# Four more chunks of each input projection from split rows and weights, and 14 taps of the long convolution on ScalarE and GpSimd

## What was changed

- The four gelu chunks of each layer are computed by `project` instead of `project_fp32`, so the GpSimd half of the splitting covers 13 quarters a layer and not nine. Their rows are already divided by the root mean square, and ScalarE applies the gelu to the PSUM bank directly; VectorE's four evacuations are gone.
- Of the 31 taps of the first chunk of the long convolution, VectorE keeps 17. For the other 14 ScalarE makes the products (`tap_product`, four buffers) and GpSimd adds them up in SBUF: six right after the GLU, and one ahead of each of eight quarters. VectorE adds the sum at the end.
- GpSimd copies the convolution states, which VectorE did, and issues its two stores of the states after the quarters.

```diff
--- before.py
+++ after.py
@@ -133,7 +133,7 @@
 DENSE_Q = PRE_MOE * QUARTERS
 
 WO_FP32 = 3
-N_NORMED = 3 * CA
+N_NORMED = N_ZAB
 NORMED_FROM = [_b["zab"] + N_ZAB - N_NORMED for _b in BASE]
 FP32_Q = [N_ZC + N_ZAB - N_NORMED, KP * KD // QBLOCKS + WO_FP32] * DEPTH
 FP32_FROM = [_q for _b in BASE for _q in (NEED[_b["zc"]] - 1, NEED[_b["zab"] + N_ZAB - 1])]
@@ -152,6 +152,10 @@
     return sum(s < q for s in SPLIT_Q)
 
 
+TAPS_AT_CHUNK = (4, 2, 0)
+TAPS_AHEAD_OF = {n: 1 for n in range(4, 12)}
+POOL_TAPS = sum(TAPS_AT_CHUNK) + sum(TAPS_AHEAD_OF.values())
+VECTOR_TAPS = (TAPS_C - POOL_TAPS, TAPS_C, TAPS_C)
 POOL_LOW = [range(splits(NEED[c] - 1), splits(NEED[c] - 1 + N_NORMED)) for c in NORMED_FROM]
 
 
...
@@ -333,6 +338,9 @@
 
             return ring[:, q // QUARTERS % RING, q % QUARTERS * (QBLOCKS * P):(q % QUARTERS + 1) * (QBLOCKS * P)]
 
+        def tap_product(n):
+            return ycat[:, 4 + n % 4, 0:SEQ]
+
         def halves(tile):
 
             return tile.rearrange("p (k n) -> p k n", n=512)
...
@@ -476,11 +484,28 @@
                 pool.affine_select(out=v, in_=v, compare_op=ALU.is_ge, fill=0.0, base=0,
                                    pattern=[[0, NHEAD], [1, P]], channel_multiplier=-1).then_inc(w_sT, 1)
 
-                pool.wait_ge(S["glu"], 2 * CC)
-                pool.dma_start(c_prompt[l], cpad[:, :, SEQ:SEQ + TAPS_C - 1]).then_inc(stored, 16)
-                pool.dma_start(c_sample[l], xc[:, :, :, :]).then_inc(stored, 16)
-
-                for i in POOL_LOW[l]:
+                pool.wait_ge(loaded, 48 * (l + 1))
+                nc.gpsimd.tensor_copy(xa[:, :, :, 0:TAPS_A - 1], sta[:, :, :, :]).then_inc(states_copied, 1)
+                nc.gpsimd.tensor_copy(xc[:, :, :, 0:TAPS_C - 1], stc[:, :, :, :]).then_inc(states_copied, 1)
+
+                taps_made = [0]
+
+                def some_taps(n):
+
+                    for _ in range(n):
+                        n = POOL_TAPS * l + taps_made[0]
+                        pool.wait_ge(tap_products, n + 1)
+                        if taps_made[0]:
+                            pool.wait_ge(pool_step, n)
+                            i = nc.gpsimd.tensor_tensor(cv[:, 0, 0:SEQ], cv[:, 0, 0:SEQ], tap_product(n), ALU.add)
+                        else:
+                            i = nc.gpsimd.tensor_copy(cv[:, 0, 0:SEQ], tap_product(n))
+                        i.then_inc(pool_step, 1)
+                        taps_made[0] += 1
+
+                some_taps(sum(TAPS_AT_CHUNK))
+                for n, i in enumerate(POOL_LOW[l]):
+                    some_taps(TAPS_AHEAD_OF.get(n, 0))
                     pool.wait_ge(dense["hi"], i + 1)
                     if i == POOL_LOW[l][0]:
                         pool.wait_ge(dense["lo"], i)
@@ -489,6 +514,11 @@
                     for c in (slice(0, 512), slice(512, 1024)):
                         ins = nc.gpsimd.tensor_tensor(wlo[:, at, c], ring_q[:, c], hi_q[:, c], ALU.subtract)
                     ins.then_inc(dense["lo"], 1)
+                assert taps_made[0] == POOL_TAPS
+
+                pool.wait_ge(S["glu"], 2 * CC)
+                pool.dma_start(c_prompt[l], cpad[:, :, SEQ:SEQ + TAPS_C - 1]).then_inc(stored, 16)
+                pool.dma_start(c_sample[l], xc[:, :, :, :]).then_inc(stored, 16)
 
                 pool.wait_ge(S["ln_b"], CB)
                 pool.dma_start(v_sample[l], lnb[:, :, SEQ:T]).then_inc(stored, 16)
@@ -835,10 +865,10 @@
                 if l:
                     average_of_sum(S["ms"], S["sq_mix"], KD - 2)
                 project_fp32(B["zc"] + 1, N_ZC - 1, gz)
-                project_fp32(B["zab"], 2 * CB, gz)
-
-                average(bank[5], D_B, [zb[:, c, :] for c in range(CB)], S["mean"], (S["gelu"], 1))
                 pe.wait_ge(split_rows["lo"], 2 * l + 2)
+                project(B["zab"], 2 * CB, *normed)
+
+                average(bank[5], D_B, [zb[:, c, :] for c in range(CB)], S["mean"], (acc_evac, B["zab"] + 1))
                 project(B["zab"] + 2 * CB, 2, *normed)
                 pe.wait_ge(S["squared"], 1)
                 average(bank[5], D_B, [sq[:, c, :] for c in range(CB)], S["variance"])
...
@@ -1044,10 +1074,24 @@
                 nc.scalar.activation(half, dst, ACT.Square, scale=0.5 ** 0.5).then_inc(signal, 1)
 
             done_hi = [0]
+            products = [0]
+
+            def tap_products_upto(l, n):
+                for n in range(products[0], POOL_TAPS * l + n):
+                    if n >= 4:
+                        act.wait_ge(pool_step, n - 3)
+                    k = TAPS_C - POOL_TAPS + n % POOL_TAPS
+                    nc.scalar.activation(tap_product(n), cpad[:, 0, k:k + SEQ], ACT.Copy,
+                                         scale=col(l, "w_conv_c", k)).then_inc(tap_products, 1)
+                    products[0] += 1
 
             def high_upto(n, S=dense):
 
                 for i in range(done_hi[0], n):
+                    for l, low in enumerate(POOL_LOW if S is dense else ()):
+                        if i in low:
+                            tap_products_upto(l, sum(TAPS_AT_CHUNK) + sum(
+                                v for m, v in TAPS_AHEAD_OF.items() if m <= i - low[0]))
                     q = SPLIT_Q[i] if S is dense else (PRE_MOE + N_EXP * UNIT_SLOTS) * QUARTERS + i
                     s = q // QUARTERS
                     if S is not dense and q % QUARTERS == 0:
@@ -1093,6 +1137,8 @@
                 S, B = L[l], BASE[l]
                 guess_of(bank[4], root[:, :], rstd[:, :], (S["ms"], 1), S["root"])
                 for c in range(CC):
+                    if c:
+                        tap_products_upto(l, sum(TAPS_AT_CHUNK[:c + 1]))
                     high_upto(dense_quarters(B["zc"] + 2 * c + 1))
                     act.wait_ge(acc_evac, B["zc"] + 2 * c + 2)
                     nc.scalar.activation(sig[:, c % 2, :], pp[:, 2 * c + 1, :], ACT.Sigmoid).then_inc(S["sigmoid_zc"], 1)
@@ -1100,17 +1146,23 @@
                         for k in (slice(0, KD - 2), slice(KD - 2, KD)):
                             act.wait_ge(split_rows["f32"], 2 * l + (1 if k.start == 0 else 2))
                             nc.scalar.activation(gh_hi[:, k, :], sq[:, k, :], ACT.Copy).then_inc(split_rows["hi"], 1)
+                        act.wait_ge(S["glu"], 1)
+                        tap_products_upto(l, TAPS_AT_CHUNK[0])
                         continue
                     if c == 1:
                         act.wait_ge(S["glu"], 2)
                 for c in range(CB):
                     high_upto(dense_quarters(B["zab"] + c))
-                    act.wait_ge(acc_evac, B["zab"] + c + 1)
-                    nc.scalar.activation(zb[:, c, :], ycat[:, c, :], ACT.Gelu_apprx_tanh).then_inc(S["gelu"], 1)
+                    act.wait_ge(acc_ready, B["zab"] + c + 1)
+                    act.wait_ge(acc_evac, B["zab"] + c)
+                    nc.scalar.activation(zb[:, c, :], bank[(B["zab"] + c) % BANKS][:, 0:T],
+                                         ACT.Gelu_apprx_tanh).then_inc(acc_evac, 1)
                 for c in range(CB, 2 * CB):
                     high_upto(dense_quarters(B["zab"] + c))
-                    act.wait_ge(acc_evac, B["zab"] + c + 1)
-                    nc.scalar.activation(zb[:, c, :], ycat[:, c, :], ACT.Gelu_apprx_tanh).then_inc(S["gelu"], 1)
+                    act.wait_ge(acc_ready, B["zab"] + c + 1)
+                    act.wait_ge(acc_evac, B["zab"] + c)
+                    nc.scalar.activation(zb[:, c, :], bank[(B["zab"] + c) % BANKS][:, 0:T],
+                                         ACT.Gelu_apprx_tanh).then_inc(acc_evac, 1)
 
                 def gate_rows(chunk):
                     high_upto(dense_quarters(chunk))
@@ -1547,14 +1599,6 @@
                 S, B = L[l], BASE[l]
                 dve.wait_ge(par_loaded, 16 * (l + 1))
 
-                def states():
-
-                    dve.wait_ge(loaded[l], 48)
-                    if l:
-                        dve.wait_ge(tails, l)
-                    nc.vector.tensor_copy(xa[:, :, :, 0:TAPS_A - 1], sta[:, :, :, :])
-                    link(nc.vector.tensor_copy(xc[:, :, :, 0:TAPS_C - 1], stc[:, :, :, :]))
-
                 reciprocal_root((S["root"], 1), bank[4])
 
 
@@ -1566,14 +1610,14 @@
                 def some_taps(n, chunks=CC):
 
                     for _ in range(n):
-                        open_chunks = [c for c in range(chunks) if taps_done[c] < TAPS_C]
+                        open_chunks = [c for c in range(chunks) if taps_done[c] < VECTOR_TAPS[c]]
                         if not open_chunks:
                             return
                         c = min(open_chunks, key=lambda c: (c == newest[0], taps_done[c]))
                         k, newest[0] = taps_done[c], c
                         taps_done[c] += 1
                         src, acc = cpad[:, c, k:k + SEQ], bank[6 + c // 2][:, c % 2 * SEQ:(c % 2 + 1) * SEQ]
-                        dst = cv[:, c, 0:SEQ] if k == TAPS_C - 1 else acc
```

(31 more changed lines are left out.)

## The program it belongs to

```python
n = rmsnorm(h, g_mix)
z = n @ w_in                       # 1024 -> 2432 columns: 19 chunks of 128
conv_a, new_a = causal_dwconv(gate_c * xa, prev_a, w_conv_a)      # 3 taps
y_a = gate_b * conv_a
zb = jax.nn.gelu(z[..., o3:o4])                                   # 4 chunks
u, v = zb[..., :D_B], layernorm(zb[..., D_B:], g_ln_b, b_ln_b)
y_b = u * chunk_mix(v, w_s, b_s)
glu = zc[..., :D_C] * jax.nn.sigmoid(zc[..., D_C:])               # 6 chunks
conv_c, new_c = causal_dwconv(glu, prev_c, w_conv_c)              # 31 taps, 3 chunks
y_c = jax.nn.silu(layernorm(conv_c + b_conv_c, g_ln_c, b_ln_c))
y = concat(rmsnorm(y_a), rmsnorm(y_b), rmsnorm(y_c))
h = h + y @ w_o
...                                # SwiGLU (layer 0) or 8 experts (layer 1), then the embedding
```

## Baseline

| | |
|---|---|
| median of three runs | 1072.76 us (1070.52 to 1072.92) |
| profiled execution | 1072.07 us, span 1070.5 us |
| TensorE busy | 1049.4 us (98% of the span) |
| VectorE busy | 888.7 us (83%) |
| ScalarE busy | 704.1 us (66%) |
| GpSimd busy | 86.1 us (8%) |
| chain that ended last | TensorE 89%, VectorE 5%, DMA 3%, ScalarE 2% |
| tap of the long convolution on VectorE, 128 x 256 | 482 ns mean |

### Its profile

The page is one execution under the profiler, slowest core; times in us unless marked ns, Lnnn a source line. Parts: engine busy times, 40 slices in busy tenths (PEclk is TensorE's granted clock), DMA queues, the critical chain, the costliest instruction groups (busy, mean ns, idle before and its releaser), DMA issues.

```text
span 1070.5 us, 16669 instructions
## 1 busy us (share of the span) xinstructions
PE 1049.4 (98%) x6027; PEld 919.3 (86%) x6027; DVE 888.7 (83%) x1293; ACT 704.1 (66%) x902; POOL 86.1 (8%) x92
## 2 busy tenths in 40 slices
PE   9999999999999999999999999999999999999997
PEld 7898999999998897788888888888888888888786
DVE  5988866566777998569989899898999998999776
ACT  3437544344454247468888888888888888888665
POOL 1440000000000350000000000100001000002000
PEclk9999999999999999999999999999999999999999
DMA  8623555555444442449999999999999999999911
GB/s 336 236 80 121 208 207 209 182 191 190 158 157 158 174 158 80 158 171 390 366 373 387 363 412 354 385 395 353 408 356 377 398 354 397 377 368 408 379 74 41
DMA packets 24343, 291.52 MB, mean 272 GB/s; under 512 B 3176, under 2 KB 3208, under 8 KB 7520
## 3 DMA queue, kind: packets, MB, share of 16 engines
q1 hardware_dynamic: 21184, 280.32, 68.4%
q0 software_dynamic: 3104, 10.46, 2.8%
HBM read 283.98 MB, written 6.79 MB: 272 GB/s over the span
## 4 chain that ended last, share of the span: by engine, by line
PE 89%; DVE 5%; DMA 3%; ACT 2%; issue 1%; POOL 0%; SPq 0%; DVEq 0%; ACTq 0%
PE bank L714 15%; PE bank L718 15%; PE bank L717 15%; PE bank L765 9%; PE bank L789 9%; PE bank L792 9%; PE bank L793 9%; DMA ring<-wstream 3%; PE bank L805 2%; PE bank L648 1%; DVE wlo L1399 1%; DVE bank L1582 1%; ACT whi L965 1%; PE bank L632 1%; PE bank L613 1%
## 5 line engine op out<-in xcount | busy, mean ns | idle before, releaser
L1399 DVE TENSOR_TENSOR wlo<-ring,whi 128x1024 fp32r<-128x1024 f32 x382 | 457.1, 1221 | 46.7 <-ACT whi L965 35.8
L965 ACT ACTIVATE whi<-ring 128x1024 fp32r<-128x1024 f32 x384 | 404.0, 1059 | 83.7 <-PE bank L714 68.2
L714 PE MATMUL bank<-whi,gh_hi 128*128 128x512 f32 x512 | 204.6, 400 | 0.2 <-DVE wlo L1399 0.2
L718 PE MATMUL bank<-whi,gh_lo 128*128 128x512 f32 x512 | 199.8, 390 | 0.0
L717 PE MATMUL bank<-wlo,gh_hi 128*128 128x512 f32 x512 | 199.5, 390 | 0.0
L789 PE MATMUL bank<-gh_hi,whi 128*128 128x264 f32 x624 | 181.0, 290 | 3.8 <-DVE gh_lo L1802 1.9
L792 PE MATMUL bank<-gh_lo,whi 128*128 128x264 f32 x624 | 177.1, 284 | 0.0
L793 PE MATMUL bank<-gh_hi,wlo 128*128 128x264 f32 x624 | 177.1, 284 | 0.0
L1061 ACT ACTIVATE whi<-ring 128x1024 fp32r<-128x1024 f32 x107 | 112.0, 1049 | 29.4 <-PE bank L789 29.2
L789 PEld LDWEIGHTS bank<-gh_hi,whi 128*128 128x128 f32 x624 | 117.8, 189 | 5.2 <-issue 2.8
L792 PEld LDWEIGHTS bank<-gh_lo,whi 128*128 128x128 f32 x624 | 117.9, 189 | 0.6
(11 more groups left out here) (290 smaller groups left out, 1355.1 us busy)
## 6 DMA issues: line engine op xcount, KB each, us to landing
ring<-wstream SPq DMA_DIRECT2D x130, 2048.0 KB, 8.7
y_rows<-work POOLq DMA_DIRECT2D x7, 512.0 KB, 8.3
ring<-wstream SPq DMA_DIRECT2D x1, 1536.0 KB, 10.2
h<-x_in SPq DMA_DIRECT2D x2, 528.0 KB, 4.1
par<-par_in SPq DMA_DIRECT2D x2, 494.5 KB, 6.8
y_out<-work SPq DMA_DIRECT2D x2, 396.0 KB, 2.4
c_sample<-xc POOLq DMA_DIRECT2D x2, 372.0 KB, 3.6
stc<-state_in SPq DMA_DIRECT2D x2, 360.0 KB, 9.5
```

The source lines that it names most:

```text
L714: mm = pe.matmul(out[:, :], xh, whi[:, pos, cols_], start=(k == 0), stop=False)
L718: mm = pe.matmul(out[:, :], xl, whi[:, pos, cols_], start=False, stop=(k == last))
L965: nc.scalar.activation(halves(whi[:, q % SPLITS, :]), unit_quarter(q), ACT.Copy).then_inc(S["hi"], 1)
L1399: v.tensor_tensor(halves(wlo[:, q % SPLITS, :]), unit_quarter(q), halves(whi[:, q % SPLITS, :].bitcast(F32)), ALU.subtract).then_inc(S["lo ...
```

## Timing with the edit

Run time went up by 1.1%.

The changed kernel takes 1083.47 us (median of 4 runs, 1082.41 to 1085.13) against 1071.66 us of the kernel before (median of 4, 1070.52 to 1072.92). The ratio is 1.0108, with a 95% interval of 1.0094 to 1.0122: slower by 11.8 us, outside the forecast range. The profiled execution took 1085.13 us, with a span of 1083.5 us.

What follows compares the result with a forecast made beforehand. TensorE was taken to set the pace, with short stops where another engine is late. The sum: 5.2 us won, 1.4 won in the tail, 4 to 5 given back, so about 2 us less: 1070.8 us, range 1066 to 1076.

Steps and rivals of the forecast that it cites:

- TensorE saves 5.2 us by four split chunks a layer, all on the path: Gelu chunks of the input projection: 2.9 us each from split rows instead of 3.56 us in fp32, saving about 5.2 us.
- The chunks behind the LayerNorm wait 2 to 3 us a layer for GpSimd: Ninth split chunk onward: TensorE waits 2 to 3 us per layer for low halves, nearly what was won.
- The order on ScalarE: LayerNorm step of the gelu rows: the next high halves come only after variance, root and scaling, with two tap products more ahead.
- the 0.6 us of the forecast: GpSimd's tap in front of eight quarters a layer: about 0.6 us each, half of a 1.26 us instruction.
- VectorE, 7 us lighter, has its convolution done before TensorE asks, which wins 1.4 us in the tail: Convolution in each layer: VectorE loses 14 taps and four evacuations, some 7 us, and ends early; 1.4 us won in all.
- the 0.7 us wait behind the convolution's squares: TensorE's wait in each layer, expected to disappear unless VectorE's sample taps collide with GpSimd.
- The collision: VectorE's sample taps and root steps each wait for 1.26 us GpSimd instructions, three or four times a layer: 1077 us.

## Looking back

### Why the prediction was wrong

The main cause is that the 14 taps moved to ScalarE and GpSimd, together with the four quarters a layer more that GpSimd splits, keep GpSimd at work where VectorE needs its turn. Undoing either brings back most of the loss. With all taps back on VectorE, and the four chunks still from split rows, the kernel took 1073.5 us instead of 1083.5 us, the time of the kernel before (ratio 1.0007, 0.9993 to 1.0021), and the mixers were 5.5 us (layer 0) and 4.2 us (layer 1) shorter. With the four chunks back in fp32 and the taps left moved it took 1075.5 us.

- **TensorE saves 5.2 us by four split chunks a layer, all on the path: about right as work, and two thirds of it on the path.** The four chunks took 11.9 us instead of 14.2 us, so 4.7 us in two layers. With the taps back the mixers were 2.5 us shorter than before in layer 0, as forecast, but only 0.9 us in layer 1, where TensorE stopped for 1.9 us on GpSimd's low half and then ran at half clock at 386 to 390 us. The time of the whole kernel didn't fall: in that profile the start and the experts were 1.1 and 0.8 us longer than in the one before, and the end of the kernel, which this change doesn't touch, was 3.2 us longer, with a gap of 2.1 us in which TensorE issued nothing and nearly 7 us at half clock against 3.4 us.
- **The chunks behind the LayerNorm wait 2 to 3 us a layer for GpSimd: right.** The stop ahead of the tenth split chunk was 2.5 us in both layers. The order on ScalarE was as described: squares, then a product (0.49 us) and a high half twice, the table load, the root, and then the scaling on VectorE. GpSimd's add took 0.73 us and not the 0.6 us of the forecast.
- **VectorE, 7 us lighter, has its convolution done before TensorE asks, which wins 1.4 us in the tail: wrong, the step that failed.** The 256-column taps were done early (in layer 0 at 66.2 us, and VectorE then waited 3.44 us for TensorE), but the convolution also has its sample taps, and they began 60.01 us behind the first root, against 60.00 us in the kernel before. There nine taps had come just ahead of them and GpSimd's last low half ended as they began; now GpSimd had low halves left for 3 us, and their three multiplications took 4.05 us and not 1.06 us. That 3.0 us is the loss of the mixers in layer 0: what TensorE's later chunk cost and what VectorE's missing taps saved ahead of that point cancel. In layer 1 the multiplications took 3.73 us against 1.07 us, and the mixers were 3.4 us longer. So nothing was won in the tail, and the 0.7 us wait behind the convolution's squares wasn't removed either. The collision was named as the way to be slower, at 1.26 us for each instruction and 1077 us in all; one multiplication alone waited 3.0 us, through three low halves, and the collision was on the path in every profile of a kernel with moved taps.
- **What ate VectorE's lead ahead of that point was not in the sum.** Early in the mixers GpSimd's adds and low halves delayed the second GLU product (1.48 for 0.42 us), its sample columns (1.23 for 0.17 us) and the low halves of the rows (3.09 for 2.42 us). The centring of the gelu rows came 39.9 us behind the first root, against 39.4 us before, though four evacuations were gone; with the taps back it came at 37.0 us. TensorE then stopped for the squares, 1.6 and 1.4 us, a wait that the kernel before didn't have.
- **The clock was not in the sum at all.** Behind the 2.5 us stop of layer 0 the granted clock was 0.50 in the window of 66 to 68 us, the 1.2 GHz level, and the neighbours were at 0.85 and 0.79. It doesn't follow each time: the changed kernel with empty instructions added to TensorE's stream had the same stop and full clock behind it, and its mixers of layer 0 took 81.6 us instead of 82.5 us, so the half clock was worth 0.9 us there. With idle matmuls in the stops the clock stayed at 1.00 in both layers, and the mixers were 1.25 and 1.4 us shorter. The Trainium skill, TensorE: Matmul & The Clock Gate, HAM oscillation, tells of a kernel whose matmuls wait for data again and again and start at the lower clock behind each wait. The traces here show the same behind stops of 1.9 and 2.5 us, but not each time: a stop of 2.7 us had no such stretch behind it in the kernel with the tap adds cut.

Each half of the change by itself is mild: the taps alone cost 0.3% (1075.5 us against 1072.2 us), the split chunks alone cost 0.1 to 0.2% in two looks (ratios 1.0007 and 1.0017), at the edge of what can be measured. Together they put 13 low halves of a quarter and 14 tap instructions on GpSimd in each layer, which in layer 0 worked from 21 to 74 us of the span with three pauses of 2.2 to 2.6 us. With the adds cut to 8 columns 4.2 us came back.

That two SBUF inputs are what is blocked is read from the rows: taps with one input in PSUM kept 0.40 us each while GpSimd worked, and the second GLU product, its sample columns, the scaling of the LayerNorm rows and the sample multiplications, all with both inputs in SBUF, each ended within 1 us behind the end of a GpSimd instruction. The Trainium skill, SBUF — State Buffer, Who interferes with whom, says that a VectorE instruction with two SBUF inputs contends with a GpSimd instruction that reads SBUF, and that one with at most one doesn't, outside the modes that use a second port; the numbers here agree.

What stays open: 6.7 of the 13.0 us between the two profiled executions lie outside the mixers, in code that is the same in both. The 1.3 us at the start are slower matmuls: in the trace's record of the granted clock the first full stretch begins at 4.7 us in the kernel before and at 7.4 us in the changed one, and over all eight profiles (4.6 to 7.6 us) the first root comes later the later it begins, whatever the kernel. The 1.6 us in the routing go with some 3 us of half clock. The 2.3 us at the end go with a gap of 2.0 us in which TensorE issued nothing; the two profiles that have neither a gap nor the half clock there, with idle matmuls and with the four chunks back in fp32, have the shortest ends (44.2 and 43.7 us, against 46.1 and 48.3 us in the kernel before and the changed one). The 1.5 us in the experts have no such sign. So part of the 11.8 us is how the clock and the gap happened to fall, and why they fell so in all four runs of the changed kernel (mean granted clock 0.991 to 0.992) is not known. Shifting TensorE's code by 144 empty instructions changed nothing in the time, so the place of the code has no support as an explanation.

### What to carry to other kernels

GpSimd is not a free engine beside VectorE: before work goes to it, list the VectorE instructions with two SBUF inputs that will run at the same time, and price each by how long GpSimd works on without a pause (here the wait was about 1 us for most, and 3.0 us for one that waited through three instructions), or keep one input in PSUM. Taking work off VectorE also moves the rest of its program forward, here into GpSimd's last instructions, which nine taps had kept it behind. Two changes that lean on the same helper engine are to be timed apart and together; here they cost 0.3% and 0.1% alone and 1.1% together. Behind a stop of TensorE the clock may be at half for a while, so its windows belong to the price of a stop, and idle matmuls in the stop show part of that price.

### What the runs showed of the hardware

A single VectorE instruction of 8 columns with two SBUF inputs took 1.23 us instead of 0.17 us beside GpSimd's low halves of 1.27 and 1.46 us, and one of 248 columns took 3.40 us instead of 0.41 us beside three of 1.3 us. A GpSimd add of 256 columns took 0.73 us when nothing collided and up to 1.56 us when VectorE's two-input instructions were there, so the blocking goes both ways. The changed kernel's stops of 2.5 us were followed by about 3 us at the 1.2 GHz level in both layers, and a stop of 1.9 us with the taps back by the same, while one stop of 2.5 us in the changed kernel with empty instructions and two of 2.7 us with the adds cut were not; what decides it is not shown.
